# A hybrid decoder trunk: the inputs of each Mamba-2 group turned in the middle of a weight tile, late first convolution taps on GpSimd, activations in pairs, and the first group mean behind a quarter

## The diff under test

In each of the four scan tiles `group_inputs` runs behind the tile's second quarter and no longer ahead of the tile; its banks are 1, 2, and 4 or 0 where they were 7, 6 and 1. The first taps of the half tiles 8 to 11 of the convolution are made by GpSimd with multiply and add by two per-partition scalars, where ScalarE made them. SiLU runs on the half tiles 8 and 9 together and on 10 and 11 together, each pair under one load of the table. The mean of group 0 stands behind the first quarter of `ssd_z` 3 and the output of group 3. On VectorE the scaling of a finished tile and the skip term stand earlier in a tile, and `core_inputs` later; the squares of group 0 stand earlier on ScalarE.

```diff
@@ -391,4 +391,4 @@
         CORE_BANKS = [(0, 3), (4, 5), (0, 3), (4, 5)]
+        TURNED_BANK = [(1, 4), (1, 0), (1, 4), (1, 0)]
         for g in range(GROUPS):
-            B.plan(("xn", g, 0), 7), B.plan(("cb", g), 6), B.plan(("xn", g, 1), 1)
             for hf in range(2):
@@ -401,6 +401,7 @@
                     B.plan(("y", g - 1, half), 1 + half)
-            for half in range(2):
-                for i in range(2):
-                    B.plan(("ab", g, half, i), 7 - i)
-        B.plan(("y_ms", 0), 0)
+            for i in range(2):
+                B.plan(("ab", g, 0, i), 7 - i)
+            B.plan(("xn", g, 0), TURNED_BANK[g][0]), B.plan(("cb", g), 2), B.plan(("xn", g, 1), TURNED_BANK[g][1])
+            for i in range(2):
+                B.plan(("ab", g, 1, i), 7 - i)
         B.plan(("z", 3, 0), 6, ("ssd_z", 3)), B.plan(("z", 3, 1), 7, ("ssd_z", 3))
@@ -408,2 +409,3 @@
             B.plan(("y", 3, half), 1 + half)
+        B.plan(("y_ms", 0), 0)
         for g in range(1, GROUPS):
@@ -486,3 +488,3 @@
             "sp_abs", "sp_ln", "a_exp", "da_ready", "acs_hi"))
-        conv_first, conv_out = sem("conv_first"), sem("conv_out")
+        conv_first, conv_first_late, conv_out = sem("conv_first"), sem("conv_first_late"), sem("conv_out")
         dec_ready, m_ready = sem("dec_ready"), sem("m_ready")
@@ -622,2 +624,11 @@
                                             ALU.mult).then_inc(gate_scaled, 1)
+            for i in range(8, 12):
+                B.released(pool, ("conv", i))
+                pool.wait_ge(conv_out, i - 1)
+                for j in range(2):
+                    blk = conv_block(i) + j
+                    last = nc.gpsimd.tensor_scalar(cvb[:, i % 2, j * T:(j + 1) * T], xr[:, i % 4, j * T:(j + 1) * T],
+                                                   colA[:, 72 + blk:73 + blk], colB[:, CONV_B + blk:CONV_B + blk + 1],
+                                                   ALU.mult, ALU.add)
+                last.then_inc(conv_first_late, 1)
             for i in XNAT_BANK:
@@ -896,4 +907,4 @@
                         B.claim(pe, ("cb", g))
-                        mm(bank[6][:, 0:T], BT[:, g, 0:P], CT[:, g, :], True, True)
-                        B.finish(mm(bank[6][:, T:T + P], BT[:, g, P:T], CT[:, g, P:T], True, True), ("cb", g))
+                        mm(bank[2][:, 0:T], BT[:, g, 0:P], CT[:, g, :], True, True)
+                        B.finish(mm(bank[2][:, T:T + P], BT[:, g, P:T], CT[:, g, P:T], True, True), ("cb", g))
 
@@ -937,3 +948,2 @@
             for tile, g in CORE_AT.items():
-                group_inputs(g)
                 for hf in range(2):
@@ -944,9 +954,6 @@
                         group_output(g - 1)
+                    if q == 1:
+                        group_inputs(g)
                     if q % 2 == 0:
                         spread(g, q // 2)
-            B.claim(pe, ("y_ms", 0))
-            pe.wait_ge(y_sq, 1)
-            for b in range(4):
-                last = mm(bank[0][:, 0:T], C("mean_g"), zr[:, b, :], b == 0, b == 3)
-            B.finish(last, ("y_ms", 0))
             for hf in range(2):
@@ -957,2 +964,7 @@
                     group_output(3)
+                    B.claim(pe, ("y_ms", 0))
+                    pe.wait_ge(y_sq, 1)
+                    for b in range(4):
+                        last = mm(bank[0][:, 0:T], C("mean_g"), zr[:, b, :], b == 0, b == 3)
+                    B.finish(last, ("y_ms", 0))
 
@@ -1360,7 +1372,10 @@
                     conv_silu(2 * i - 1)
-                    conv_first_tap(i, (2 * i, 2 * i + 1))
-                if before == ("ssd_x", 3):
-                    conv_first_tap(5, (10,))
+                    if i < 4:
+                        conv_first_tap(i, (2 * i, 2 * i + 1))
+                if before == ("ssd_x", 2):
+                    logs_and_exps()
                 if before == ("ssd_z", 1):
                     nc.scalar.preload_act_table(ACT.Silu)
+                    conv_silu(10)
+                    conv_silu(11)
                     gate_silu([0, 1])
@@ -1390,9 +1405,4 @@
                     nc.scalar.preload_act_table(ACT.Silu)
+                    conv_silu(8)
                     conv_silu(9)
-                    conv_first_tap(5, (11,))
-                    logs_and_exps()
-                if before == ("ssd_z", 0):
-                    nc.scalar.preload_act_table(ACT.Silu)
-                    conv_silu(10)
-                    conv_silu(11)
                     logs_and_exps()
@@ -1427,7 +1437,6 @@
                     conv_first_tap(0, (0, 1))
-                if (kind, t) == ("ssd_x", 3):
-                    conv_silu(8)
-                    logs_and_exps()
                 if (kind, t) in CORE_AT:
                     core(CORE_AT[kind, t], 0)
+                if before == ("ssd_z", 1):
+                    gated_squares([0])
                 attention(4 * n + 2)
@@ -1446,4 +1455,2 @@
                     core(CORE_AT[kind, t], 1)
-                if before == ("ssd_z", 1):
-                    gated_squares([0])
                 if before == ("ssd_z", 3):
@@ -1775,3 +1782,6 @@
             def conv_taps(i):
-                dve.wait_ge(conv_first, i + 1)
+                if i < 8:
+                    dve.wait_ge(conv_first, i + 1)
+                else:
+                    dve.wait_ge(conv_first_late, i - 7)
                 for tap in range(3):
@@ -1798,3 +1808,3 @@
                         B.ready(dve, ("cb", g))
-                        B.release(tt_(cbm[:, g % 2, :], bank[6][:, 0:T + P],
+                        B.release(tt_(cbm[:, g % 2, :], bank[2][:, 0:T + P],
                                       cst[:, CONSTS["upto"][0]:CONSTS["upto_again"][1]], ALU.mult), ("cb", g))
@@ -1803,2 +1813,3 @@
 
+                B.released(dve, ("cb", g))
                 dve.wait_ge(dec_ready, 2 * g + half + 1)
@@ -1863,4 +1874,7 @@
                     decay_sums()
-                if (kind, t) in CORE_AT:
-                    core_inputs(CORE_AT[kind, t])
+                if before == ("ssd_x", 3):
+                    conv_scale(10)
+                    conv_scale(11)
+                if before[0] == "ssd_z" and before[1] < 3:
+                    scale_z(before[1])
                 if before in CORE_AT:
@@ -1873,7 +1887,2 @@
                     attention(4 * n)
-                if before == ("ssd_x", 3):
-                    conv_scale(10)
-                    conv_scale(11)
-                if before[0] == "ssd_z" and before[1] < 3:
-                    scale_z(before[1])
                 if n == 0:
@@ -1908,2 +1917,4 @@
                     conv_taps(11)
+                if before in CORE_AT:
+                    skip(CORE_AT[before])
                 if before == ("ssd_out", 0):
@@ -1925,4 +1936,4 @@
                     ssd_norm(0)
-                if before in CORE_AT:
-                    skip(CORE_AT[before])
+                if (kind, t) in CORE_AT:
+                    core_inputs(CORE_AT[kind, t])
                 if before == ("ssd_z", 3):
```

## What the kernel has to compute

```python
def ssd_mixer(h, w_in, conv_w, conv_b, dt_bias, a_log, d_skip, norm_w, w_out):
    proj = h @ w_in                       # z (2048), x (2048), B and C (4 groups x 128 each), dt (32)
    ...
    xbc = jax.nn.silu(causal_depthwise_conv(xbc, conv_w, conv_b))      # 4 taps
    ...
    y = ssd_chunked(xs, dt, a, bm, cm) + d_skip.astype(jnp.float32)[:, None] * xs
    y = y.reshape(b, s, SSD_D_INNER) * jax.nn.silu(z.astype(jnp.float32))
    y = rms_norm(y.reshape(b, s, SSD_GROUPS, SSD_D_INNER // SSD_GROUPS),
                 norm_w.reshape(SSD_GROUPS, SSD_D_INNER // SSD_GROUPS)).reshape(b, s, SSD_D_INNER)
    return y.astype(h.dtype) @ w_out
```

## The kernel as it stood

| | before |
|---|---|
| median of 3 runs | 1569.48 us (1568.81 to 1572.78) |
| the profiled execution, its own time | 1572.1 us |
| its span, first to last instruction | 1570.3 us |
| granted TensorE clock, mean | 0.992 |
| TensorE busy | 1542.2 us, 98% of the span |
| VectorE busy | 1285.8 us, 82% |
| ScalarE busy | 1114.8 us, 71% |
| GpSimd busy | 52.1 us, 3% |
| DMA, mean over the span | 290 GB/s |
| the scan's tiles on TensorE, `ssd_x` 3 to `ssd_z` 2 | 450 to 528 us of the span |

### Its profile

How to read it: one execution, slowest core, us unless ns; L and a number is a source line. 1 busy time by engine, 2 the same in 40 slices (tenths; PEclk the granted TensorE clock), 3 DMA queues, 4 the chain that set the end, 5 groups by cost and what they waited for, 6 DMA issues and landing times.

```text
span 1570.3 us, 24402 instructions
## 1 busy us (share of the span) xinstructions
PE 1542.2 (98%) x8953; PEld 1342.7 (86%) x8953; DVE 1285.8 (82%) x1512; ACT 1114.8 (71%) x1341; POOL 52.1 (3%) x45
## 2 busy tenths in 40 slices
PE   9999999999999999999999999999999999999997
PEld 7879999999998898888888888888888888888885
DVE  5776655555787777999999999999999999999996
ACT  5676444444577766888888878888888888788785
POOL 0001100010000000000000000000000000000000
PEclk9999999999999999999999999999999999999999
DMA  9335545544443359999999999999999999999980
GB/s 330 127 115 184 191 161 192 184 162 169 153 162 108 108 188 395 382 386 380 392 386 357 393 387 353 393 388 352 394 389 351 394 387 352 394 387 353 394 325 11
DMA packets 188256, 455.75 MB, mean 290 GB/s; under 512 B 4088, under 2 KB 4586, under 8 KB 188186
## 3 DMA queue, kind: packets, MB, share of 16 engines
q1 hardware_dynamic: 185082, 444.54, 76.7%
q0 software_dynamic: 2928, 10.17, 2.5%
q10 hardware_dynamic: 176, 0.07, 0.0%
HBM read 449.52 MB, written 5.26 MB: 290 GB/s over the span
## 4 chain that ended last, share of the span: by engine, by line
issue 56%; PE 33%; DVE 5%; ACT 3%; POOL 2%; DMA 1%; POOLq 0%; DVEq 0%; ACTq 0%
PE bank L672 33%; DVE split_mem L1627 1%; DVE mem L1782 1%; POOL mem L646 1%; ACT split_mem L1166 1%; POOL out L638 1%; DMA h_rows<-mem 1%; ACT mem L1284 0%; ACT mem L1285 0%; DVE split_mem L2171 0%; ACT mem L1250 0%; DVE mem L1584 0%; ACT L1130 0%; DVE mem L1653 0%; DVE mem L1793 0%
## 5 line engine op out<-in xcount | busy, mean ns | idle before, releaser
L672 PE MATMUL bank<-split_mem 128*128 128x256 f32 (+1 forms) x8064 | 1449.8, 340 | 3.9 <-DVE split_mem L2171 1.3
L672 PEld LDWEIGHTS bank<-split_mem 128*128 128x128 f32 x8064 | 1250.5, 191 | 172.6 <-issue 7.1
L2171 DVE TENSOR_TENSOR split_mem<-mem,split_mem 128x1024 fp32r<-128x1024 f32 x668 | 806.3, 1223 | 65.7 <-ACT split_mem L1512 24.7
L1512 ACT CAST split_mem<-mem 128x1024 fp32r<-128x1024 f32 x672 | 704.7, 1051 | 189.8 <-PE bank L672 187.9
L1627 DVE TENSOR_TENSOR split_mem<-mem,split_mem 128x1024 fp32r<-128x1024 f32 x172 | 213.7, 1254 | 124.2 <-ACT split_mem L1166 123.9
L1166 ACT CAST split_mem<-mem 128x1024 fp32r<-128x1024 f32 x172 | 177.5, 1042 | 131.6 <-PE bank L672 128.4
L672 PE MATMUL bank<-mem 128*64 128x256 f32 (+7 forms) x310 | 41.2, 338 | 1.8 <-DVE mem L1561 1.5
L1519 ACT ACTIVATE mem<-bank,small 96x512 f32<-96x512 f32 x56 | 38.4, 686 | 2.1 <-DVE small L2116 2.1
L672 PEld LDWEIGHTS bank<-mem 128*128 128x128 f32 (+2 forms) x310 | 30.8, 170 | 9.4 <-issue 4.6
L2178 DVE TENSOR_TENSOR mem<-mem,bank 96x512 f32<-96x512 f32 x56 | 37.9, 676 | 0.0
L1782 DVE SCALAR_TENSOR_TENSOR mem<-mem,colA 128x253 f32<-128x253 f32 (+2 forms) x72 | 31.6, 480 | 3.7 <-ACT mem L1250 2.8
(11 more groups left out here) (198 smaller groups left out, 466.4 us busy)
## 6 DMA issues: line engine op xcount, KB each, us to landing
mem<-moe_w_gate SPq DMA_DIRECT2D x56, 2048.0 KB, 9.8
mem<-moe_w_up SPq DMA_DIRECT2D x56, 2048.0 KB, 9.8
mem<-moe_w_down SPq DMA_DIRECT2D x56, 2048.0 KB, 10.2
mem<-ssd_w_in SPq DMA_DIRECT2D x10, 2048.0 KB, 7.9
mem<-ffn_w_gate SPq DMA_DIRECT2D x7, 2048.0 KB, 8.3
mem<-ffn_w_up SPq DMA_DIRECT2D x7, 2048.0 KB, 8.0
mem<-ffn_w_down SPq DMA_DIRECT2D x7, 2048.0 KB, 7.9
mem<-attn_w_in SPq DMA_DIRECT2D x5, 2048.0 KB, 11.6
```

What stands on the lines that cost most here:

```text
L672: return nc.tensor.matmul(o, lhsT, rhs, start=start, stop=stop, skip_group_check=shared)
L1512: nc.scalar.copy(wsplit[:, EXPERT_BUFFER[n % SPLITS], 0, :].rearrange("p (k n) -> p k n", n=w.shape[2]), quarter(w, q)).then_inc(w_hi, 1)
L2171: tt_(lo, quarter(w, q), hi.bitcast(F32), ALU.subtract).then_inc(w_lo, 1)
```

## Expected

The prediction took TensorE, busy for 98% of the span, to bound the kernel. From 1569.5 us it took 8.4 us of removed waits and added 1 us for new ones: 1562.0 us, range 1559.5 to 1567.5.

## Measured

New time over old: 0.9928, so faster.

The changed kernel takes 1559.43 us (median of 4 runs, 1558.58 to 1559.80), the kernel before 1570.29 us in the same runs (1568.81 to 1572.78): ratio 0.9928, 95% interval 0.9911 to 0.9946. That is 10.9 us, or 0.7%, faster. A second measurement of the changed kernel gave 1559.37 us. The forecast was 1562.0 us with a range down to 1559.5 us: faster as forecast, but by more.

The account below looks back on a forecast made before the run.

Parts of the forecast that it names:

- TensorE sets the pace, and what it wins in the mixer reaches the end: Whole span: TensorE is busy for 98%, so time taken off it in the mixer should reach the end in full.
- The waits at the second spread, 5.0 us, go: First three scan tiles: all six TensorE waits for ScalarE to empty the first spread's banks vanish, 5.0 us in sum.
- The mean of group 0, 3.4 us, goes, by earlier squares and a later product: At group 0's mean: TensorE's 3.4 us wait for ScalarE's squares vanishes, with squares earlier and the product later.
- The sum is the waits, 8.4 us: Mixer: the gain is the length of the seven removed TensorE waits, 8.4 us; no product is removed.
- 1 us for new waits: Mixer: 1 us taken off the gain for TensorE's late turning, VectorE's taps waiting for GpSimd, and group 0's later norm.
- the norm starts some 6 us later: Group 0's norm starts some 6 us later in its tile and must end before the output tile.
- The places where it feared trouble: Scan tiles: turning needs banks freed by VectorE's skip term, about 1 us slack; VectorE's taps wait for GpSimd's 1.3 us operation.
- The rival: VectorE falls behind with its low parts, holding TensorE 3 us in each of four tiles: 1573 us; slower overall given 0.05.

## Looking back

### Why the forecast was right in direction and too small in size

The main cause of the 10.9 us: in the kernel before, a scan tile was as long as the loop that hands over the banks of the decay spreads, and not as TensorE's own work. From group output to group output a tile took 20.8 to 20.9 us; TensorE's own work in it is 17.5 us, which is what it takes in the changed kernel where nothing is waited for. TensorE waited for ScalarE to empty these banks at both halves of the second spread. Where the quarter behind these waits ran at full clock, it waited for the same two banks again, when the turning of the next group claimed them. The change removes all of these waits. The trace from the start of `ssd_x` 3 to the router went from 146.4 to 134.7 us, and the scan tiles account for 9.4 us of that.

ScalarE stands last in this loop but was not full: in two scan tiles of 20.8 and 20.9 us it was busy for 17.2 and 15.7 us. Between 440 and 545 us it waited 11.5 us for VectorE's convolution taps and 7.2 us for VectorE's scaling of finished tiles, and VectorE waited 2.1 us for TensorE's turning at the head of the tile. The change touches all three engines, and VectorE's new order was never run without TensorE's, so the share of each link stays open.

Step by step:

- *TensorE sets the pace, and what it wins in the mixer reaches the end.* Right. The router started 12.25 us earlier and the span ended 12.4 us earlier, and ScalarE's casts in the expert stage were idle for 190 us in both kernels, nearly all of it on TensorE's account.
- *The waits at the second spread, 5.0 us, go.* Right; none is left in the changed kernel. One size in the reasoning was off: the turning and the BC product, put between the two spreads, were counted as 0.6 + 0.8 + 0.6 us, but the rows overlap, and from start to start they take 1.44 us. Either half of the change would nearly do it. With the turning moved, on its new banks and with VectorE's new order, 0.5 us of the 5.0 were left. With ScalarE's relief alone (late first taps on GpSimd, activations in pairs, table loads and squares earlier) 0.3 us were left at one spread and 0.8 us at the turning behind it. Each half alone made a new wait that the other removes: the first left group outputs waiting 2.8 us for VectorE's product of the decays, and the second left the turning at the head waiting 4.4 us for the last pair of activations, with 2.7 us more in throttled products behind that. They gained 7.7 and 6.3 us from the start of `ssd_x` 3 to the router; together they make 11.7.
- *The mean of group 0, 3.4 us, goes, by earlier squares and a later product.* Right, but one of the two would have done. With the squares early and the product left in its old place nothing waits there, and with the product moved alone the 3.4 us are gone too. The later product is the one that costs: a wait of 0.57 us for the banks of the last spread, and later group norms, with waits of 0.64 and 0.48 us in the output tiles. With the product put back in the changed kernel it took 1555.58 us, and the trace from `ssd_x` 3 to the router was 2.1 us shorter.
- *The sum is the waits, 8.4 us.* This is the step that failed. By the traces it should have been 15.4 us. Start to start, the first three tiles cost 3.7, 3.3 and 3.4 us over TensorE's own work (18.43, 20.84 and 20.90 us from turning to turning, against 14.7, 17.5 and 17.5), where the waits that the profile lists there make 1.9, 1.5 and 1.6. The mean cost 5.0 us, not 3.4: its wait, and 1.6 us by which the mean and its quarter were slower (6.3 against 4.7 us from the start of the mean to the next group output). In the trace that the forecast was read from, the missing part stands as slow products: in the quarter behind each wait the granted clock was 0.61 to 0.68, and the quarter took 4.3 to 4.6 us in place of 3.1. The forecast put the time behind a wait at nothing.
- *But a full clock alone would not have won it.* With the gaps filled by dummy products the clock stayed at 1.00, and the kernel gained 2.0 us, not 6. In the scan tiles it gained next to nothing: TensorE came to the turning sooner, and waited 0.3 and 0.5 us there for the spread's banks. While the quarter was slow, that wait did not show. A slow stretch and the wait it covers are one loss, not two, and only a change that also frees the banks gets it back. The Trainium skill, in "Perfetto Trace Analysis", section "Optimization Strategy", reads a gap that repeats on the engine that should be saturated as a possible lack of SBUF or PSUM for the next tile. The trace agrees: waits of 0.7 to 1.2 us came in the same place of three tiles, for two banks that both spreads and the turning shared.
- *1 us for new waits.* Too low. The changed kernel gives back 3.5 us: 1.0 us in one tile, where a group output waits 0.69 us for VectorE's product of the decays; 0.6 us at the banks of the last spread; and 2.0 us in the output tiles. 2.1 us of these hang on the mean's new place; with the product put back 0.7 us in the output tiles stay, for which the trace names no wait. The forecast had seen that the norm starts some 6 us later, and counted it within the 1 us. With 15.4 us won and 3.5 given back the net is 11.9 us, where the trace shows 11.7.
- *The places where it feared trouble mostly held.* There is no wait at the turning for the banks that the skip term frees. GpSimd's first taps took 1.3 us for a half tile at first and 1.9 to 2.1 us later, where 1.3 us was expected; they held VectorE up for 0.6 us once and TensorE never. The rival, VectorE falling behind with its low parts and holding TensorE 3 us in each tile, did not come: no low part holds TensorE in the scan, and one does for 0.48 us in the output tiles. The 2.8 us for VectorE's product of the decays, with the turning moved but ScalarE not relieved, are another thing, as VectorE itself waited 8.7 us for ScalarE's decays there.

That 1562.0 us came within 2.6 us of the measured time is partly luck: the gain was put 7.0 us too low and the new waits 2.5 us too low, and the two pull against each other.

Two things stay open. The slow quarters are read from one execution of the kernel before, which took 1572.1 us against a median of 1570.3 us and had a mean clock of 0.992, as low as in only one of 30 later runs; most had 0.994 or 0.995. In other executions the same time over TensorE's own work can show more as waits and less as slow products: with the mean's product moved alone the trace has the spread's waits with the clock at 1.00 behind them, and the tiles took 20.6 and 20.9 us all the same. And the clock between 15 and 30 us of the span differs between traces (0.77, 0.89 or 1.00), in a part where the kernels are the same. Whether that hangs on the kernel or on chance was not tried.

### What to carry to other kernels

When a saturated engine has short waits that come back in every tile, do not only add them up: take the tile's length from start to start and set it against the engine's own work at full clock. The difference is the most that can be won, here 15.4 us where the listed waits made 8.4. Look up the granted clock behind each wait, but ask what the engine would have met had it come sooner; filling the gap with dummy products answers that. Follow the chain behind the engine that is waited for, too: here ScalarE was late because it waited for VectorE. And where a wait can be removed from two sides, try first the one that makes the data earlier; moving the consumer later pushes all that hangs on it, which cost 2.1 us here.

### What the runs showed of the hardware

In the kernel before, two waits of 1.2 and 0.7 us with half a microsecond of products between them had a granted clock of 0.61 in the next quarter behind them, and waits of 0.8 and 0.7 us had 0.61 too. In the kernel with the mean's product moved, three such pairs of about the same lengths had 1.00 behind them. Single waits of 0.5 to 0.7 us had quarters of normal length behind them, and so had single ones of 2.2 and 2.3 us; one of 3.4 us had 0.68 in the quarter behind it, and one of 4.4 us had 0.60 over the next 7.2 us. Near 16 us of the span all eight traces have a single wait of 0.8 to 1.4 us; behind it the clock stayed at 1.00 in three of them, after waits of 0.8, 1.1 and 1.4 us, and fell in five, after waits of 0.9 to 1.0 us (mean 0.89 or 0.77 between 15 and 30 us). So the length of a wait alone did not tell here whether the clock falls. A pair of short waits can be followed by almost as much lost time in slow products (1.5 us of it behind 1.9 us of waiting, and 1.5 behind 1.5), or by none, and the profile has to be asked for each.
